# Four groups of attention steps moved two or three operands later, with more filler matmuls ahead of three waits

## The edit

Four groups of steps in `ATT_AT` are put behind later operands: `P0 S01.1 S00.1` from operand 0 to 2 of unit 208; `S01.5` to `S01.8`, with `S00.5` and `S00.6`, from `(1, 1)` to `(1, 3)` of unit 210, and the three entries behind them also two operands on, `S00.9` into unit 212; `D1.7 D1.8` from operand 0 to 3 of unit 213; `D3.7 D3.8` from `(0, 1)` to `(0, 3)` of unit 220. Ahead of the wait in step 12 of the head `D7` there are 10 filler matmuls where there were 4, and the two steps `sum` at the end get 4 and 6 where they had none.

```diff
@@ ATT_AT
-    (208, 0): "P0 S01.1 S00.1", (208, 4): "S01.2", (209, 1): "S01.3", (209, 4): "S00.2",
+    (208, 2): "P0 S01.1 S00.1", (208, 4): "S01.2", (209, 1): "S01.3", (209, 4): "S00.2",
     (210, 0, 1): "S01.4", (210, 0, 3): "S00.3", (210, 0, 7): "S00.4",
-    (210, 1, 1): "S01.5 S00.5 S01.6 S01.7 S00.6 S01.8", (210, 1, 3): "S01.9 S00.7", (210, 1, 5): "S01.10 S00.8",
-    (210, 1, 7): "S00.9",
-    (212, 0): "D1.s D1.0 S00.10", (212, 1): "D1.1 D1.2", (212, 3): "D1.3", (212, 4): "D1.4 D1.5", (212, 5): "D1.6",
-    (213, 0): "D1.7 D1.8", (213, 5): "D1.9", (213, 7): "D1.10",
+    (210, 1, 3): "S01.5 S00.5 S01.6 S01.7 S00.6 S01.8", (210, 1, 5): "S01.9 S00.7", (210, 1, 7): "S01.10 S00.8",
+    (212, 0): "S00.9 D1.s D1.0 S00.10", (212, 1): "D1.1 D1.2", (212, 3): "D1.3", (212, 4): "D1.4 D1.5", (212, 5): "D1.6",
+    (213, 3): "D1.7 D1.8", (213, 5): "D1.9", (213, 7): "D1.10",
...
-    (220, 0, 1): "D3.7 D3.8", (220, 0, 5): "S40.0 D3.9 S40.1", (220, 0, 7): "D3.10 S40.2",
+    (220, 0, 3): "D3.7 D3.8", (220, 0, 5): "S40.0 D3.9 S40.1", (220, 0, 7): "D3.10 S40.2",
@@ TensorE, kind "D"
                 elif s == 12:
                     if n == 7:
-                        unread(bank(1), 4)
+                        unread(bank(1), 10)
                     e.wait_ge(*D_a.at(n, "sq"))
@@ TensorE, kind "sum"
                 i, = a
+                unread(bank(5), 6 if i else 4)
                 if i == 0:
                     e.wait_ge(*pg_g.at(6))
```

## The computation

```python
def second_block(x, p, w_in, w_o, ...):
    xn = rmsnorm_2(h, g_attn)
    sb_q, sb_k, sb_v, d_q, d_k, d_v = jnp.split(xn @ w_in, offsets, axis=-1)
    sb_out = stick_breaking_attention(sb_q, sb_k, sb_v)        # 8 heads of 64: steps "S"
    diff_out = differential_attention(d_q, d_k, d_v, lam, rel_bias)  # 4 heads, 8 maps: steps "D"
    h = h + jnp.concatenate([merge(sb_out), merge(rmsnorm(diff_out))]) @ w_o
    ...                                                       # gated FFN with a convolution
    xn = rmsnorm_2(h, g_ple)
    h = h + jax.nn.sigmoid(xn @ w_ple_gate) * (p @ w_ple_proj)
    return rmsnorm_2(h, g_final)                              # "sum": its sums of squares

def stick_breaking_attention(q, k, v):
    z = q @ k.T * scale
    log_not = where(past, log_sigmoid(-z), 0)
    between = reverse_cumsum(log_not) - log_not               # a triangular matmul, step 5
    return where(past, exp(log_sigmoid(z) + between), 0) @ v  # step 9

def differential_attention(q, k, v, lam, rel_bias):
    probs = softmax(q @ k.T * scale + bias)                   # maps 0 and 1: steps 0 and 3
    w = probs[:, :, 0] - lam * probs[:, :, 1]                 # step 6
    return w @ v                                              # transposes step 7, product step 10
```

## Baseline

| what | before |
|---|---|
| median of 3 runs | 1909.64 us (1908.81 to 1911.33) |
| profiled execution, its own time | 1910.33 us |
| its span | 1908.6 us |
| TensorE (PE) busy | 1885.5 us (99%), 8693 matmuls |
| VectorE (DVE) busy | 1020.5 us (53%) |
| ScalarE (ACT) busy | 794.9 us (42%) |
| GpSimd (POOL) busy | 227.8 us (12%) |
| chain that ended last, by engine | PE 93%, DVE 3%, ACT 2%, issue 1% |
| mean granted clock of TensorE | 0.996 |

### Its profile

One profiled execution on the slowest core, in us unless ns is written; L12 is line 12 of the kernel. 1 busy time (PEld: TensorE's weight loads), 2 busy tenths in 40 slices (PEclk: granted clock), 3 DMA queues, 4 the chain that ended last, 5 costly groups with the idle time before them and its releaser, 6 DMA issues.

```text
span 1908.6 us, 21266 instructions
## 1 busy us (share of the span) xinstructions
PE 1885.5 (99%) x8693; PEld 1558.5 (82%) x8693; DVE 1020.5 (53%) x1279; ACT 794.9 (42%) x1061; POOL 227.8 (12%) x258
## 2 busy tenths in 40 slices
PE   9999999999999999999999999999999999999997
PEld 7888888878888788888888888888878888888885
DVE  5444443357455666664444444655565777774335
ACT  5423222246444656442232222556554444443234
POOL 2000001201300111130000022100004100000212
PEclk9999999999999999999999999999999999999998
DMA  4432323342242222423223223333213323223331
GB/s 160 165 101 88 101 98 99 100 158 92 74 144 66 89 89 89 143 89 100 98 91 109 91 97 100 122 100 100 89 34 111 100 89 110 89 97 104 97 111 55
DMA packets 54178, 192.66 MB, mean 101 GB/s; under 512 B 7016, under 2 KB 7272, under 8 KB 53184
## 3 DMA queue, kind: packets, MB, share of 16 engines
q1 hardware_dynamic: 48896, 169.89, 27.1%
q0 software_dynamic: 4176, 19.82, 3.1%
q10 hardware_dynamic: 1008, 1.58, 0.2%
HBM read 179.18 MB, written 11.03 MB: 100 GB/s over the span
## 4 chain that ended last, share of the span: by engine, by line
PE 93%; DVE 3%; ACT 2%; issue 1%; DMA 0%; DVEq 0%; SPq 0%; ACTq 0%
PE psum L1773 93%; ACT at L840 1%; DVE wl L1179 1%; DVE zv L1176 0%; DMA x<-in_xT 0%; ACT wh L840 0%; PE psum L2176 0%; DVE x L1173 0%; DVE at L1534 0%; DVE vl L1179 0%; DVE mg L1173 0%; DVE sl L1179 0%; ACT L836 0%; DVE us L1173 0%; ACT us L840 0%
## 5 line engine op out<-in xcount | busy, mean ns | idle before, releaser
L1773 PE MATMUL psum<-xh,wh 128*128 128x512 f32 x1760 | 694.3, 395 | 1.7 <-DVE wl L1179 1.3
L1773 PE MATMUL psum<-xh,wl 128*128 128x512 f32 x1760 | 685.3, 389 | 0.0
L1773 PE MATMUL psum<-xl,wh 128*128 128x512 f32 x1760 | 685.2, 389 | 0.0
L1179 DVE TENSOR_TENSOR wl<-wraw,wh 128x1024 fp32r<-128x1024 f32 (+1 forms) x314 | 401.5, 1286 | 397.3 <-ACT wh L840 396.2
L840 ACT ACTIVATE wh<-wraw 128x1024 fp32r<-128x1024 f32 (+1 forms) x314 | 325.5, 1047 | 361.1 <-PE psum L1773 359.5
L1773 PEld LDWEIGHTS psum<-xh,wh 128*128 128x128 f32 x1760 | 330.6, 188 | 78.6 <-issue 8.7
L1773 PEld LDWEIGHTS psum<-xl,wh 128*128 128x128 f32 x1760 | 330.7, 188 | 69.9 <-issue 2.9
L1773 PEld LDWEIGHTS psum<-xh,wl 128*128 128x128 f32 x1760 | 330.4, 188 | 69.2
L1632 POOL TENSOR_TENSOR ssq<-x 128x512 f32<-128x512 f32 x5 | 5.2, 1038 | 714.4 <-DVE x L1258 454.1
L1773 PE MATMUL psum<-wh,xh 128*128 128x512 f32 (+1 forms) x256 | 88.3, 345 | 0.4 <-ACT zv L840 0.4
L1773 PE MATMUL psum<-wh,xl 128*128 128x512 f32 (+1 forms) x256 | 86.0, 336 | 0.0
(11 more groups left out here) (313 smaller groups left out, 2210.4 us busy)
## 6 DMA issues: line engine op xcount, KB each, us to landing
wraw<-in_w_ffn SPq DMA_DIRECT2D x86, 512.0 KB, 3.3
wraw<-in_w_down SPq DMA_DIRECT2D x44, 512.0 KB, 3.2
wraw<-in_w_up SPq DMA_DIRECT2D x44, 512.0 KB, 3.5
wraw<-in_w_qg SPq DMA_DIRECT2D x28, 512.0 KB, 3.3
wraw<-in_w_att SPq DMA_DIRECT2D x24, 512.0 KB, 3.2
wraw<-in_w_dn SPq DMA_DIRECT2D x22, 512.0 KB, 3.3
wraw<-in_w_zu SPq DMA_DIRECT2D x16, 512.0 KB, 3.2
wraw<-in_w_zv SPq DMA_DIRECT2D x8, 512.0 KB, 3.5
```

The source lines that it names most:

```text
L1179: return e.tensor_tensor(dst, src, hi.bitcast(F32), ALU.subtract)
L1773: return e.matmul(dst, lhsT, rhs, start=start, stop=stop, skip_group_check=skip)
```

## Timing with the edit

The kernel needs nearly the same time, 0.27% less.

| | before | after |
|---|---|---|
| median of 9 runs | 1909.64 us (1908.16 to 1911.33) | 1904.79 us (1904.46 to 1905.38) |
| profiled execution, its own time | 1910.33 us | 1904.96 us |
| its span | 1908.6 us | 1903.2 us |
| PE busy | 1885.5 us, 8693 matmuls | 1887.1 us, 8709 matmuls |
| mean granted clock | 0.996 | 0.998 |

The medians differ by 4.85 us. The ratio of the runs is 0.9973, with a 95% interval from 0.9965 to 0.9981, so the kernel after is some 0.27% faster. The runs of the kernel after also lie much closer together, within 0.9 us where those of before span 3.2 us.

A forecast was written before the change was run, and what follows sets the result against it. The prediction took TensorE to bound the kernel, busy for 99% of the span with 93% of the chain of waits. Its terms summed as 1909.6 - 3.7 - 1.2 - 0.1 = 1904.6 us, range 1902.4 to 1908.0.

The forecast's parts named there:

- The moved steps: First scores and transposes of D1 and D3: later operands fill TensorE's waits, returning 1.2 + 2.5 = 3.7 us.
- The steps behind the first scores: Cumulative sums behind the first scores: they move by the same two operands, since their data comes as late as before.
- No new waits where steps were brought closer together: Steps following the moved ones: still two to four operands between them; all engines keep their work.
- The filler ahead of the D7 wait: Step 12 of D7: six more matmuls cut the idle stretch to 0.3 us; clock loss mostly returns, 1.2 us.
- The fillers at the end: The two sums: fillers hardly lengthen anything; the last sum may run faster, 0.2 us at most, 0.1 counted.
- The way to the other side: D1, S00.9 and fillers: waits only move, fillers cost some 1.5 us, clock falls: 1911 us; slower by over 0.2%: 0.04.

## Afterwards

### Why the prediction was right

The prediction was 1904.6 us, and the median is 1904.79. Its parts, one by one:

**The moved steps, forecast at 3.7 us: right, a little short.** The main cause of the measured gain is that TensorE, busy for 99% of the span, waited four times in the early attention for data of VectorE: 1.2 us ahead of the first scores, 0.2 ahead of the cumulative sums behind them, 1.6 and 1.0 ahead of the transposes of D1 and D3. It now does independent projection matmuls in that time. With the new step table alone the kernel took 1905.79 us, 4.25 us less than the kernel before on the same chip, and the trace gives 3.90 us from the start of the first unit touched to the last sum, of 5.03 for the whole change. The forecast left out the 0.2 us of the cumulative sums. It also took the first wait for one of the scores on their data; they waited for VectorE to write the low part of the values (`avl`, until 1219.08, the scores at 1219.18), while their own operands had long been there. That comes just as late after the change, so the term stands.

**The steps behind the first scores had to move along, since their data comes as late as before: right.** With that group alone put back (the cumulative sums `S01.5` and the three entries behind them), TensorE waited 1.23 us for it and lost 1.40 us in the trace; the kernel took 1905.83 us. The cumulative sums start 20.0 us behind the scores whether TensorE waits for them or not.

**No new waits where steps were brought closer together: right, though not as reasoned.** After the change the trace has no wait of TensorE between 1200 and 1400 us. The forecast gave as its reason that two to four operands still lie between the moved steps and the next. For `S00.9` and `S00.10` that is not so: both now stand behind operand 0 of unit 212, with only the first steps of D1 between them. No wait came of it.

**The filler ahead of the D7 wait, forecast at 1.2 us: the right sum by a wrong road.** The forecast had six more filler matmuls keep the clock up behind the wait in step 12 of the head D7. It took the low clock there to cost 1.7 us, from its mean of 0.92 over 21 us, and counted 1.2 us as the mean of getting that back or not. The mechanism was right: the wait ends no earlier, and with ten fillers for four the clock stays at its upper level of 2.4 GHz behind them, where it fell to 1.2. The cost was put too high and the part won too low, and that the two cancel is luck. In the profiled executions all of the cost was won, and all of it was 1.2 us: 7.70 us against 6.47 from the column sums to the same later instruction.

The 1.7 us of lost work are right, but TensorE waits there anyway. Behind the column sums come eight more fillers and then the cumulative sums of S60, for which VectorE has to write `al`. At the upper clock eight matmuls 0.23 us apart take 1.8 us, and the cumulative sums start 2.22 us behind the first of them. So some 0.4 us of lost work are free, by this estimate, and 1.7 - 0.4 = 1.3 is near the 1.23 measured, and the 1.17 with the moves alone. Work lost to a low clock is lost time only where no wait behind it takes it up. With the ten fillers alone the kernel took 1908.90 us, 1.14 less, by an interval that includes no gain; it is the trace, with 1.22 us less from the first unit touched to the last sum, that shows this part.

The Trainium skill, "TensorE: Matmul & The Clock Gate", section "Wait — 56ns, not 53.3ns?", has matmuls start 106.7 ns apart at 128 columns while the array is cold, which is to say at the lower clock. The trace agrees: in the slow stretch with the moves alone two matmuls of 384 columns each start 0.32 us ahead of the next (at 1417.33, 1417.65 and 1417.97), three times that. At full clock the second of them is 0.18 us ahead (1417.54 to 1417.72 in the kernel after).

**The fillers at the end, forecast at up to 0.2 us: nothing.** With these alone the kernel took 1910.40 us against 1910.04, ratio 0.9992 to 1.0010, and both sums take as long as before. Their clock had not been low: the granted clock of 0.53 over the last 11 us belongs to a stretch in which TensorE has nothing left to do.

**The way to the other side did not come.** The forecast's case for a slower kernel was that the waits only move on and that the fillers outlast theirs. The waits did not move on, and the fillers lie within waits. Their cost is real past that: with sixteen instead of ten ahead of the D7 wait the column sums came 0.87 us later in the trace, and the last sum 0.68.

The parts add up to 3.90 + 1.22 = 5.1 us in the traces, against 5.03 for the whole change between the same two instructions, and to 4.25 + 1.14 = 5.4 us in the medians, against 4.85, with 1.5 to 1.7 us of uncertainty on each. So the medians show the moves beyond doubt, and only the traces part the rest.

### What to carry to other kernels

Where one engine is busy throughout, list its few idle stretches, and put each waiting step just so many independent operations later as the wait is long; then follow the chain behind it, as a step whose data is set by the moved one must move by as much, or the wait comes back there (1.23 us here). Fillers ahead of a wait that can't be filled with work cost nothing up to the end of the wait; past it they do (here six more put the column sums 0.87 us later), and they win something only where the clock falls behind the wait and TensorE's work there is what sets the time. Price them by the start times of the same instruction before and after, not by the mean clock.

### What the runs showed of the hardware

The same wait of 1.7 us ahead of the same column sums cost 1.2 us in two executions (the kernel before, and the moves alone) and 2.8 in a third, of a kernel that differs from the one before only at its end. In the third the clock fell sooner and stayed at 0.5 for longer: by windows of 0.5 us it fell some 2.4, 2.0 and 0.2 us behind the start of the column sums, and TensorE lost 1.7, 1.7 and 3.4 us of work by it. The Trainium skill, "TensorE: Matmul & The Clock Gate", section "What's actually happening", says that the activity monitor runs freely and isn't reset when a kernel starts, so that the point where the clock changes shifts from run to run; the three executions agree with that, though they can't prove it.

The mean granted clock of a whole execution doesn't measure this fall alone. Over the last 11.6 us, behind the start of the last sum, the clock averaged 0.57 in the profiled execution before, and 0.69 to 0.73 in the seven others. That is 1.4 to 1.9 us more of lost work, as much as the fall in D7, and it costs no time, since TensorE has nothing left to do. So only about half of the step from 0.996 to 0.998 between the two kernels' profiled executions is the fall that the fillers prevent. The times leave it open too: the kernel before had runs with a mean of 0.996 and of 0.997, with medians of 1910.89 and 1909.80 us on one chip, but of 1909.82 and 1909.74 on the other.

What makes the clock fall behind one wait and not behind another these runs don't settle. In the three profiled executions that had it, the wait of 1.6 us ahead of the transposes of D1 left the clock at 1.00, and the one of 1.7 us in D7 didn't in the three that had that. The two differ by little more than 0.1 us, but also in what follows: behind the latter come eight matmuls of one column that fill another 0.9 us. No run separates the two. Nor does any run tell why with the ten fillers alone seven of eleven runs still had 0.997, while all nine of the whole change had 0.998. The other waits of the attention, which that kernel kept, are one suspect, though in its profiled execution the clock stayed at 1.00 behind all of them; the low clock at the end is another.
